# Token norm of a decoder trunk: squares and sums moved from GpSimd to ScalarE and TensorE

**Profiler page.** How to read it: one execution, slowest core, us unless ns; L and a number is a source line. 1 busy time by engine, 2 the same in 40 slices (tenths; PEclk the granted TensorE clock), 3 DMA queues, 4 the chain that set the end, 5 groups by cost and what they waited for, 6 DMA issues and landing times.

```text
span 1366.1 us, 13825 instructions; the slowest of 8 cores (1348.2 to 1366.1 us)
## 1 busy us (share of the span) xinstructions
PE 1175.3 (86%) x4999; PEld 875.4 (64%) x4999; DVE 1054.7 (77%) x917; ACT 897.8 (66%) x911; POOL 197.2 (14%) x150
## 2 busy tenths in 40 slices
PE   2799889898989899999999898888888888888777
PEld 2577667676768676767667676666656556655544
DVE  6977777777775778777777788777787877788887
ACT  4557667666664666676666676766676766677665
POOL 6500000000000000000000001000077777300000
PEclk9699999999999999999999999999999999899999
DMA  8689999999999999999999999999998988799997
GB/s 289 223 282 333 334 325 337 322 325 333 323 339 323 336 331 314 343 335 317 334 336 335 337 340 319 325 321 318 328 342 301 309 302 287 261 334 334 330 334 258
DMA packets 105860, 435.43 MB, mean 319 GB/s; under 512 B 11760, under 2 KB 12224, under 8 KB 105792
## 3 DMA queue, kind: packets, MB, share of 16 engines
q1 hardware_dynamic: 105792, 434.54, 95.5%
HBM read 433.97 MB, written 0.52 MB: 318 GB/s over the span
## 4 chain that ended last, share of the span: by engine, by line
DMA 34%; PE 32%; DVE 18%; ACT 11%; issue 3%; POOL 2%; ACTq 0%; SPq 0%; DVEq 0%
DMA raw<-weights 29%; PE ps L986 14%; DVE w_lo L675 14%; PE ps L1000 10%; ACT w_hi L493 9%; DMA raw<-w_out 5%; PE ps L973 3%; DVE act L681 2%; PE ps L1022 2%; POOL w_lo L475 1%; PE ps L935 1%; POOL bias L457 1%; PE ps L1158 1%; DMA vec<-small 0%; ACT s L581 0%
## 5 line engine op out<-in xcount | busy, mean ns | idle before, releaser
L675 DVE TENSOR_TENSOR w_lo<-raw,w_hi 128x1024 fp32r<-128x1024 f32 (+4 forms) x711 | 952.8, 1372 | 261.8 <-ACT w_hi L493 257.6
L493 ACT ACTIVATE w_hi<-raw 128x1024 fp32r<-128x1024 f32 (+3 forms) x711 | 814.8, 1172 | 351.6 <-DMA raw<-weights 279.2
L986 PE MATMUL ps<-w_hi,act 128*128 128x512 f32 x896 | 305.7, 423 | 121.2 <-DVE w_lo L675 112.6
L986 PE MATMUL ps<-w_lo,act 128*128 128x512 f32 x896 | 288.5, 404 | 0.0
L986 PEld LDWEIGHTS ps<-w_hi,act 128*128 128x128 f32 x896 | 159.5, 194 | 199.4 <-DVE w_lo L675 156.1
L1000 PE MATMUL ps<-w_hi,act 128*128 128x512 f32 x768 | 250.8, 408 | 0.0
L986 PEld LDWEIGHTS ps<-w_lo,act 128*128 128x128 f32 x896 | 172.8, 193 | 42.0
L1000 PEld LDWEIGHTS ps<-w_hi,act 128*128 128x128 f32 x768 | 154.0, 202 | 32.6
L1000 PE MATMUL ps<-w_lo,act 128*128 128x512 f32 x384 | 156.0, 406 | 0.0
L475 POOL TENSOR_TENSOR w_lo<-raw,w_hi 128x224 fp32r<-128x224 f32 x107 | 123.1, 1171 | 183.9 <-ACT w_hi L493 183.1
L1000 PEld LDWEIGHTS ps<-w_lo,act 128*128 128x128 f32 x384 | 77.5, 202 | 15.8
(11 more groups left out here) (155 smaller groups left out, 718.9 us busy)
## 6 DMA issues: line engine op xcount, KB each, us to landing
raw<-weights SPq DMA_DIRECT2D x445, 512.0 KB, 8.6
raw<-weights SPq DMA_DIRECT2D x179, 768.0 KB, 8.2
raw<-w_out SPq DMA_DIRECT2D x64, 512.0 KB, 11.9
raw<-weights SPq DMA_DIRECT2D x13, 792.0 KB, 7.8
raw<-weights SPq DMA_DIRECT2D x19, 536.0 KB, 8.4
x<-x_t SPq DMA_DIRECT2D x8, 512.0 KB, 10.4
res<-x_res SPq DMA_DIRECT2D x1, 512.0 KB, 7.3
tab<-table SPq DMA_DIRECT2D x1, 332.5 KB, 8.2
```

The source lines that it names most:

```text
L493: a.activation(w_hi[:, hi_place(c)], raw[:, raw_place(c)], ACT.Copy).then_inc(hi_done, 1)
L675: v.tensor_tensor(w_lo[:, raw_cols], raw[:, raw_cols], up(w_hi[:, hi_cols]), ALU.subtract).then_inc(split_done, 1)
L986: m = mm(ps[:, bank + n, :], st, w[:, n * BANK:(n + 1) * BANK], start=(k.first and part == 0), stop=(k.last and part == 1))
```

**Starting point.**

| what | value |
|---|---|
| time, median of 3 runs | 1383.17 us (1382.55 to 1392.38) |
| profiled execution, slowest core | span 1366.1 us |
| spans of the 8 cores | 1348.2 to 1366.1 us |
| busy: PE, DVE, ACT, POOL | 86%, 77%, 66%, 14% of the span |
| DMA | 435.43 MB, mean 319 GB/s |
| weight and x queue | 95.5% of the time of 16 engines |
| GpSimd's squares and sums of x (lines 432, 435, 437) | 1.9 + 18.3 + 20.7 us, first start 5.95 us, last end about 61 us |
| sums over partitions (line 1077) | 94.0 to 95.9 us |

**Reference program.**

```python
def rms_norm(x, g):
    y = x * lax.rsqrt(jnp.mean(x * x, axis=-1, keepdims=True) + EPS)
    return y * g

h = rms_norm(x, norm_g)
proj = h @ w_in                      # 4096 x 19504: pool, q, gates, 6 x kv, merge
pool_out = pool_mixer(...) * silu(pool_z)
nsa_out = nsa_sequence(...) * silu(nsa_z)
y = gm[:, :, 0] * (pool_out @ w_pool_up) + gm[:, :, 1] * (nsa_out @ w_nsa_up)
return x + y @ w_out
```

**Patch.** ScalarE squares one piece of x behind every third chunk, from chunk 7 on, into two buffers in turn. TensorE multiplies each square by a 128 x 128 matrix of ones, two fp32 matmuls of 512 columns a piece, all 16 added up in one PSUM bank: every partition then holds the sums of all tokens (for even and odd tiles apart). At chunk 31 VectorE takes from them, by a product with the identity and a sum over the row, the token of its partition, and by a product with `fold` the core's own token in the order of the products. GpSimd is left with the power. The table loses its 128 columns `C_DUP`, and the waits for `rstd2_done` become waits for `rstd_done`.

```diff
@@ constants
-C_DUP = C_DISTC + NC
-C_SLOPE = C_DUP + P
+C_SLOPE = C_DISTC + NC
...
-SS_AT = 25
+SQ_AT, SQ_EVERY = 7, 3
+MS_AT = SQ_AT + SQ_EVERY * (X_PIECES - 1) + 3
@@ buffers
-    x_sq = view("x_sq", tok_at, [P, XK * T])
-    x_sum = view("x_sum", tok_at + 4096, [P, XK * T])
+    x_sq = view("x_sq", tok_at, [P, 2, XK * T])
-    ones = sized("ones", [P, 1])
+    ones = sized("ones", [P, P])
-    row_ms = sized("row_ms", [P, TT])
-    rstd = sized("rstd", [P, TT])
-    rstd2 = sized("rstd2", [P, 1])
+    row_ms = sized("row_ms", [P, TT + 1])
+    row_rs = sized("row_rs", [P, TT + 1])
+    rstd, rstd2 = row_rs[:, 0:TT], row_rs[:, TT:TT + 1]
@@ GpSimd
-            for i in range(X_PIECES):
-                pool.wait_ge(x_landed[i], 16)
-                piece = x[:, i * XK:(i + 1) * XK, :].rearrange("p k t -> p (k t)")
-                if i == 0:
-                    g.tensor_tensor(x_sum[:], piece, piece, ALU.mult).then_inc(sum_done, 1)
-                else:
-                    pool.wait_ge(sum_done, i)
-                    g.tensor_tensor(x_sq[:], piece, piece, ALU.mult).then_inc(sq_done, 1)
-                    pool.wait_ge(sq_done, i)
-                    g.tensor_tensor(x_sum[:], x_sum[:], x_sq[:], ALU.add).then_inc(sum_done, 1)
             pool.wait_ge(const_set, 2)
             pool.wait_ge(ms_done, 1)
-            power(rstd[:], row_ms[:]).then_inc(rstd_done, 1)
+            power(row_rs[:], row_ms[:]).then_inc(rstd_done, 1)
@@ ScalarE
+            def square_x(i):
+                if i >= 2:
+                    se.wait_ge(ss_psum, i - 1)
+                a.activation(x_sq[:, i % 2, :], x[:, i * XK:(i + 1) * XK, :].rearrange("p k t -> p (k t)"),
+                             ACT.Square).then_inc(sq_done, 1)
...
                 if c < N:
                     split_hi(c)
+                for i in range(X_PIECES):
+                    if c == SQ_AT + SQ_EVERY * i:
+                        square_x(i)
@@ VectorE
+            def mean_squares():
+
+                dve.wait_ge(ss_psum, X_PIECES)
+                dve.wait_ge(tab_landed, 16)
+                token = tmp[:].rearrange("p (t h n) -> p t h n", t=TT, h=2)
+                for h in range(2):
+                    sums = ps[:, SIDE, h * T:(h + 1) * T]
+                    m = v.tensor_tensor(token[:, :, h, :], sums.rearrange("p (t n) -> p t n", t=TT),
+                                        ident.unsqueeze(1).to_broadcast([P, TT, P]), ALU.mult)
+                m.then_inc(ss_step, 1)
+                dve.wait_ge(ss_step, 1)
+                v.reduce_sum(row_ms[:, 0:TT], tmp[:].rearrange("p (t n) -> p t n", t=TT), AX.X).then_inc(ss_step, 1)
+                dve.wait_ge(ss_step, 2)
+                own = tmp[:, 0:2 * OWN].rearrange("p (h n) -> p h n", h=2)
+                for h in range(2):
+                    m = v.tensor_tensor(own[:, h, :], ps[:, SIDE, h * T + HALO:h * T + NEAR], fold[:, 0:OWN], ALU.mult)
+                m.then_inc(ss_step, 1)
+                dve.wait_ge(ss_step, 3)
+                v.reduce_sum(row_ms[:, TT:TT + 1], tmp[:, 0:2 * OWN], AX.X).then_inc(ss_step, 1)
+                dve.wait_ge(ss_step, 4)
+                mean_plus_eps(row_ms[:], row_ms[:], D).then_inc(ms_done, 1)
...
-                if c == SS_AT + 2:
-                    dve.wait_ge(ss_psum, 1)
-                    mean_plus_eps(row_ms[:], ps[:, SIDE, 0:2], D).then_inc(ms_done, 1)
-                if c == SS_AT + 5:
-                    dve.wait_ge(dup_psum, 1)
-                    v.tensor_copy(rstd2[:], ps[:, SIDE, 2:3]).then_inc(rstd2_done, 1)
+                if c == MS_AT:
+                    mean_squares()
@@ TensorE
+            def sum_squares(i):
+
+                pe.wait_ge(sq_done, i + 1)
+                for n in range(XK // 2):
+                    m = mm(ps[:, SIDE, :], ones[:], x_sq[:, i % 2, n * BANK:(n + 1) * BANK], start=(i == 0 and n == 0),
+                           stop=(i == X_PIECES - 1 and n == XK // 2 - 1))
+                m.then_inc(ss_psum, 1)
...
-                if c == SS_AT:
-
-                    pe.wait_ge(sum_done, X_PIECES)
-                    for t in range(TT):
-                        for k in range(XK):
-                            m = mm(ps[:, SIDE, t:t + 1], x_sum[:, k * T + t * P:k * T + (t + 1) * P], ones[:],
-                                   start=(k == 0), stop=(k == XK - 1))
-                    m.then_inc(ss_psum, 1)
-                if c == SS_AT + 3:
-                    pe.wait_ge(rstd_done, 1)
-                    pe.wait_ge(tab_landed, 16)
-                    mm(ps[:, SIDE, 2:3], tab[:, C_DUP:C_DUP + P], rstd[:, 0:1], start=True, stop=True).then_inc(
-                        dup_psum, 1)
+                for i in range(X_PIECES):
+                    if c == SQ_AT + SQ_EVERY * i + 1:
+                        sum_squares(i)
```

More of the change, by code:

```diff
@@ L316, in trunk @@
     const_set = sem("const_set")
-    sq_done, sum_done = sem("sq_done"), sem("sum_done")
-    ss_psum, ms_done, rstd_done, dup_psum, rstd2_done = (
-        sem(n) for n in ("ss_psum", "ms_done", "rstd_done", "dup_psum", "rstd2_done"))
+    sq_done, ss_psum, ss_step, ms_done, rstd_done = (
+        sem(n) for n in ("sq_done", "ss_psum", "ss_step", "ms_done", "rstd_done"))
     left_first, left_second = sem("left_first"), sem("left_second")
@@ L515, in leave @@
                     if b == 0:
-                        se.wait_ge(rstd2_done, 1)
-                    a.activation(tok[:, b % 2, 0:BANK], src, ACT.Copy, scale=rstd2[:]).then_inc(left_first, 1)
+                        se.wait_ge(rstd_done, 1)
+                    a.activation(tok[:, b % 2, 0:BANK], src, ACT.Copy, scale=rstd2).then_inc(left_first, 1)
             def leave_kv(p):
@@ L623, in _ @@
                     se.wait_ge(weights_free, GATE_AT + 1)
-                    se.wait_ge(rstd2_done, 1)
-                    a.activation(g_tok[:], ps[:, TURNED, 0:GATES], ACT.Copy, scale=rstd2[:]).then_inc(gate_tok, 1)
+                    se.wait_ge(rstd_done, 1)
+                    a.activation(g_tok[:], ps[:, TURNED, 0:GATES], ACT.Copy, scale=rstd2).then_inc(gate_tok, 1)
                 if c == GATE_AT + 16:
@@ L696, in leave @@
                 else:
-                    v.tensor_scalar(tok[:, b % 2, BANK:WIDTH], src, rstd2[:], None, ALU.mult).then_inc(left_second, 1)
+                    if b == 0:
+                        dve.wait_ge(rstd_done, 1)
+                    v.tensor_scalar(tok[:, b % 2, BANK:WIDTH], src, rstd2, None, ALU.mult).then_inc(left_second, 1)
             def leave_kv(p):
@@ L1095, in _ @@
                         for k in range(4):
-                            m = mm(ps[:, SIDE, k:k + 1], tmp[:, k * P:(k + 1) * P], ones[:], start=True, stop=True)
+                            m = mm(ps[:, SIDE, k:k + 1], tmp[:, k * P:(k + 1) * P], ones[:, 0:1], start=True, stop=True)
                         m.then_inc(q_ss, 1)
@@ L1106, in _ @@
                     pe.wait_ge(gate_tok, 1)
-                    pe.wait_ge(rstd2_done, 1)
+                    pe.wait_ge(rstd_done, 1)
                     mm(ps[:, SIDE, 64:64 + GATES], fold, g_tok[:], start=True, stop=True).then_inc(gate_fold, 1)
@@ L1178, in tables @@
         tab[0:NEAR, C_BAND + w * OWN:C_BAND + (w + 1) * OWN] = mean - (back == 0)
-    tab[:, C_DUP:C_DUP + P] = row[:, None] == HALO + row[None, :] // 2
     first = place[::CMP_STRIDE]
```

**Forecast.** VectorE was taken to set the pace in the first 70 us and transfers to be the limit from 80 us on. Sum: 1383.2 - 14 (transfers) + 2 (matmuls) + 1 (VectorE's chain) = 1372 us, range 1362 to 1380.

**After the run.** New time over old: 0.9923, so faster.

| | before | after |
|---|---|---|
| time, median of 11 runs | 1387.44 us | 1373.76 us |
| ratio of the times, 95% interval | | 0.9923 (0.9896 to 0.995) |
| GpSimd busy | 197.2 us | 155.3 us |
| ScalarE busy | 897.8 us | 909.3 us |
| TensorE busy | 1175.3 us | 1197.4 us |

The account below looks back on a forecast made before the run.

Parts of the forecast that it names:

- VectorE is held up by GpSimd: First 70 us: GpSimd's squares and sums stretch VectorE's instructions; two rows of the profile alone carry 11.3 us of excess.
- 14 us of lost transfer time come back: First 80 us: 17.6 us of transfer time lost, about 3.5 us of it start-up that stays; some 14 us return.
- The price of the new path, 3 us: TensorE's matmuls on chunks 8 to 29, partly hidden by the ring, charged 2 us; VectorE's chain after the last sum, 1 us.
- sixteen matmuls of 0.9 us: TensorE, chunks 8 to 29: fp32 matmuls of 512 columns, 14 us in all, less 2 us for sixteen short records that go.
- VectorE's new chain: VectorE after the last sum: two products and sums over rows, 2 to 3 us, mostly ahead of need; charged 1 us.
- The way to a slower time: TensorE's clock stays low, sums cost some 28 us, the ring fills behind TensorE: about 1388 us; slower given 0.06.

**Why the prediction was right, and which of its terms was too small.**

The prediction was 1372 us (1362 to 1380), 11 us or 0.8% less, for this reason: GpSimd's squares of x hold up VectorE in the first 70 us, TensorE and the ring of weights then wait for VectorE, the full ring stops the transfers, and what the transfers gain early lasts to the end. The ratio was 0.9923 (0.9896 to 0.995), 10.7 us less. The main cause is the one forecast, and runs that took away or put back only GpSimd's work show it. With seven eighths of GpSimd's squares and sums left out of the kernel before, and nothing put in their place, the time fell by 16.8 us (ratio 0.9878, 0.9846 to 0.991). With the same work put back on GpSimd beside the new path, for a result that nobody reads, the gain was gone (ratio 1.0015, 0.9985 to 1.0044).

A milestone helps to divide the gain: the start of ScalarE's write of `g_tok`, behind the high part of chunk 34, as the median of the eight cores. It stood at 106.9 us before and at 97.9 us after.

**VectorE is held up by GpSimd: right, 26 us.** Four norm remainders took 9.20 us beside GpSimd's work and 1.69 us without. The mean of one fell from 1018 to 480 ns with the change, that of a subtraction of 1072 columns from 1938 to 1271 ns; VectorE's work of the first 70 us before, 61.6 us, would take 35.7 us at the new means. Single instructions of VectorE end 0.28 to 0.29 us behind GpSimd's. In that stretch VectorE was the limit: the chain of waits of the kernel before runs through it without a gap from 12 to 72 us. With GpSimd writing SBUF by memsets instead, 28.6 us busy in the first 80, the means were 479 and 1270 ns and the ratio was 0.9906 (0.9874 to 0.9939). So of the two kinds of work tried on GpSimd, the one that reads SBUF holds up VectorE and the one that only writes it does not. The Trainium skill says so on its page "SBUF — State Buffer", section "Who interferes with whom": a VectorE instruction with two SBUF inputs contends with a GpSimd instruction that reads SBUF and not with one that only writes it, and the pair of ports that they share is locked exclusively. The traces of both kernels and of the run with memsets agree with it, with the means just given.

**14 us of lost transfer time come back: right.** The DMA share up to 80 us went from 0.78 to 0.96, that is 0.18 x 80 = 14.4 us. With GpSimd's sums left out and no new path the milestone came 14.2 us earlier (92.7 us). The gain can be read as bytes. Moved by 120 us, from the rates of the stretches on the slowest core, and put into time at 328 GB/s (the slowest cores moved 324 to 329 from 120 to 1000 us):

| kernel | MB by 120 us | more than before | at 328 GB/s | `g_tok` earlier | time less, from the ratio |
|---|---|---|---|---|---|
| before | 32.9 | | | | |
| before, one piece of eight on GpSimd | 38.4 | 5.5 | 17 us | 14.2 us | 16.8 us |
| after, small matmuls for seven pieces | 37.2 | 4.3 | 13 us | 13.1 us | 15.7 us |
| after, with memsets on GpSimd | 36.1 | 3.2 | 10 us | 9.7 us | 12.9 us |
| after | 36.0 | 3.1 | 10 us | 9.1 us | 10.7 us |
| after, with the old work on GpSimd | 30.6 | -2.3 | -7 us | -6.0 us | -2.1 us |

The order is the same in all three measures, and for the faster kernels so is the size within some 3 us, which is less than the intervals of the ratios (some 4 us to either side): as far as these runs can tell, what is gained by 120 us stays. In the last row the milestone is 6 us late and the end 2 us, but the interval of that end reaches from 6.0 us more to 2.1 us less, so that it stays open whether part of a loss is made up.

**The price of the new path, 3 us: too small.** The prediction charged 2 us for the matmuls and 1 us for VectorE's chain. At the milestone the whole new path costs 5.2 us (97.9 us, against 92.7 us for the kernel before without GpSimd's sums). The term that was too small is that of the matmuls: with those of seven pieces cut to 64 columns `g_tok` came 4.1 us earlier, at 93.8 us. Their own time was estimated well: sixteen matmuls of 0.9 us, 14 us. But from 61 to 92 us the chain of waits of the kernel after runs through TensorE alone, TensorE was busy 10.00 of 10 us at 70 to 90 us, and the transfers sank to 267 GB/s at 90 to 100 us, where the run with the small matmuls had 335. The gross gain, 14 us forecast, is not shown to be off: it was 14.2 us at the milestone and 16.8 us in the whole time, with 12.4 to 21.2 by the interval. That the sum met the ratio within 0.3 us is in part luck, as the interval reaches from 6.9 to 14.4 us and the matmuls cost twice their charge. How gain and price split in the whole time is less sure, as the intervals of these runs overlap.

**VectorE's new chain: its length as estimated, but not ahead of need.** The prediction had it at 2 to 3 us, mostly before anyone needs it. Its five steps run from 92.25 to 94.64 us, 2.4 us, and TensorE waited 0.53 us for the subtraction behind it. GpSimd's power follows, 2.25 us, and ScalarE stood 0.26 us for the scale; with the small matmuls it stood 0.99 us. That is most of the 1.1 us by which that run's milestone is behind the one without the new path (93.8 against 92.7 us), so that the charge of 1 us was about right.

**The way to a slower time did not come.** The prediction feared TensorE at the lower clock with the new matmuls on it. After the change the granted clock was 0.74 at 30 to 40 us, where TensorE had stood 3.86 us just before, and 1.00 in every stretch of 10 us from 40 to 120 us; in the kernel before it was 0.50 to 0.83 from 30 to 70 us. It took no matmuls to raise it: with GpSimd's sums left out and none added, the clock up to 80 us rose from 0.81 to 0.94 as well. How much of the gain goes through the clock no run separates; as VectorE was busy 10.00 of 10 us in every stretch from 20 to 70 us of the kernel before, TensorE's clock was not what limited it there.

**What to carry to other kernels.**

An engine that is 14% busy and that nobody waits for can hold up the one that sets the pace. Look in GpSimd's busy stretches at the length of VectorE's instructions, as the standing is counted as busy time, and compare one form there with the same form later. Where GpSimd must have work beside VectorE's instructions with two SBUF inputs, give it work that reads no SBUF (the memsets here cost VectorE nothing), or keep it out of the stretch in which VectorE is the limit. When work moves to another engine, charge it by whether that engine has gaps in that stretch: of the 14 us of matmuls here an estimated 10 us were taken away in one run, and only 4 us came back at the milestone. And look at who needs the result next: here the scale came 0.26 us after ScalarE wanted it, and 0.99 us after it with the short matmuls.

**What was not expected of the hardware.**

While both engines had work, they took turns one instruction at a time: in the kernel before, four of VectorE's instructions of 0.48 us each waited for one of GpSimd's of 1.9 to 3.9 us, so that 1.7 us of work took 9.2 us. Short instructions of VectorE suffered most. Those of 256 columns were stretched by a factor of 2.1 in the mean (1018 against 480 ns), those of 1072 columns by 1.5 (1938 against 1271 ns), those of 1584 columns by 1.27 (2288 against 1808 ns). GpSimd pays as well: its addition of 1024 columns took 3.85 us where a subtraction of VectorE's was under way for another 1.58 us when it began, and 2.40 to 2.46 us in four other places.
